# Hybrid GLA and short-convolution layer on eight cores: second pass's x tiles in the memory of the norm weights, keys transposed by DMA, a new order, and an end without GpSimd

### Which function is being tuned?

```python
h = rmsnorm(x, norm_gain)
q, k, v, g_gla, gk_lr, u, b_gate, c_gate, g_conv = split(h @ w_in)        # 1024 -> 3600
gk = log_sigmoid(gk_lr @ w_gk_up + b_gk) / 16                             # decay, per key channel
S_t = diag(exp(gk_t)) S_{t-1} + k_t^T v_t;  o_t = q_t S_t                 # 4 heads, dk 64, dv 128
o = rmsnorm(o, gla_norm_gain) * silu(g_gla)
yc = b_gate * conv3(c_gate * u) * silu(g_conv)                            # 512 channels
y = rmsnorm(x + concat(o, yc) @ w_out, final_norm_gain)
# outputs: y of prompt and sample, last S and last two rows of c_gate * u of each sequence
```

### Which lines change?

Five things change together, and the plan is made anew from them.

- `fg_sb` and `ng_sb` (the two norm weights, 128x1024 f32 each) become pools of one buffer that are used twice: the third and fourth x tile of the second pass are loaded into them first, and the norm weights after that. The second pass's x work is stated ahead of the first pass's other operations.
- In passes two to four the keys are transposed by DMA into `kz`, not by TensorE and a copy; in the first pass TensorE transposes them still. `kz` loses its zero halves.
- The state products use half-wide weights that write the two halves of the partitions, for two chunks in one bank; all four states of a pass are computed ahead of the chunks' attention, with six buffers for their bf16 copies (two before).
- The plan assumes traced landing times for the first transfers, nothing on the queue before 12 us, and 600 KB for an x tile. The last pass's x loads for the residual are planned 20 instead of 14 us ahead, and the sample's x at 74 us.
- In the last tile two products by the norm weight go from GpSimd to VectorE.

```diff
+    DMA_BEGIN = 12.0
...
-    dma_free = [0.0]
+    dma_free = [self.DMA_BEGIN]
...
-    if o.bytes:
+    if o.land:
+        o.fin = o.land
+    elif o.bytes:
         dma_free[0] = max(dma_free[0], now + dur) + o.bytes / self.RATE
...
-    KZ = pool("kz", 1, [128, 4, 2, 2, 128], BF16)
+    KZ = pool("kz", 1, [128, 4, 2, 128], BF16)
...
-    SBF = pool("Sbf", 2, [128, 2, 128], BF16)
+    SBF = pool("Sbf", 6, [128, 2, 128], BF16)
...
-    fgb = one("fg_sb", [128, D], F32)
-    ngb = one("ng_sb", [128, D], F32)
+    FG, NG = pool("fg_sb", 1, [128, D], F32), pool("ng_sb", 1, [128, D], F32)
+    fgb, ngb = FG.new(), NG.new()
...
-    dma("sp", lambda e: e.dma_start(out=fgb.t[:], in_=fg_d), fgb.slot, [], [fgb.r], 72, 512 * KB, rel=72.0)
-    dma("sp", lambda e: e.dma_start(out=ngb.t[:], in_=ng_d), ngb.slot, [], [ngb.r], 100, 512 * KB, rel=95.0)
...
+def load_norms():
+    dma("sp", lambda e: e.dma_start(out=fgb.t[:], in_=fg_d), _Late(fgb), [], [fgb.r], 72, 512 * KB, rel=72.0, after=x_ops[7:8])
+    dma("sp", lambda e: e.dma_start(out=ngb.t[:], in_=ng_d), _Late(ngb), [], [ngb.r], 100, 512 * KB, rel=95.0)
...
-    xb = X.new()
+    xb = (home or X).new()
...
-    xb = x_load(r0 + t * 128, kl if i else 0.1 * t, kl if i else 0.0)
+    xb = x_load(r0 + t * 128, kl if i else 0.1 * t, kl if i else 0.0, {2: NG, 3: FG}.get(t) if i == 1 else None)
...
-    op("pool", lambda e, q=q: e.tensor_tensor(out=xb.t[:, Q[q]], in0=xb.t[:, Q[q]], in1=fgb.t[:, Q[q]], op=ALU.mult), 0.65,
+    op("dve", lambda e, q=q: e.tensor_tensor(out=xb.t[:, Q[q]], in0=xb.t[:, Q[q]], in1=fgb.t[:, Q[q]], op=ALU.mult), 0.4,
...
+    if i < 1:
...
+    else:
+        for p in range(2):
+            dma("sp", lambda e, p=p: e.dma_start(out=kz.t[:, :, p, :], in_=kt[p].t[:], transpose=True), _Tslot(kz, p),
+                [kt[p].r], [kz.R[p]], p0 + 8, 512 * KB)
...
+    sus = [PS.new(), PS.new()]
+    for s2 in range(2):
+        op("pe", lambda e, s2=s2: [e.matmul(out=sus[s2].t[hh * 64:(hh + 1) * 64, b * 256 + p * 128:b * 256 + (p + 1) * 128],
+                                            lhsT=kz.t[:, 2 * s2 + b, p, hh * 64:(hh + 1) * 64],
+                                            rhs=vts_[2 * s2 + b].t[:, (2 * p + hh) * 128:(2 * p + hh + 1) * 128],
+                                            start=True, stop=True, skip_group_check=True) for b in range(2) for p in range(2) for hh in range(2)],
+           0.163 + 0.225 + 0.095, kz.R + [vts_[2 * s2].r, vts_[2 * s2 + 1].r], [sus[s2].r], p0 + 23)
...
-    op("pe", lambda e, su=su, c=c, v=v: [e.matmul(out=su.t[:, p * 128:(p + 1) * 128], lhsT=kz.t[:, c, p, hh, :],
-                                                  rhs=v.t[:, (2 * p + hh) * 128:(2 * p + hh + 1) * 128],
-                                                  start=(hh == 0), stop=(hh == 1)) for p in range(2) for hh in range(2)],
-       0.39, [kz.r, v.r], [su.r], kc_ + 1)
...
-    xb = x_load(SEQ, base - 22, base - 22)
+    xb = x_load(SEQ, 74.0, 74.0)
...
     load_weights()
+    hT1 = item_x(1, 86.0)
+    load_norms()
     for i in range(4):
-        item(i, 12.0 + 74.0 * i, i == 3, hT0 if i == 0 else item_x(i, 12.0 + 74.0 * i))
+        item(i, 12.0 + 74.0 * i, i == 3, [hT0, hT1][i] if i < 2 else item_x(i, 12.0 + 74.0 * i))
```

More of the change, by code:

```diff
@@ L126 @@
     __slots__ = ("eng", "alts", "reads", "writes", "key", "deps", "succ", "bytes", "n", "out",
-                 "ready", "left", "fin", "start", "bufs", "seq", "fill", "dslot", "rel", "after", "ev", "wts", "port")
+                 "ready", "left", "fin", "start", "bufs", "seq", "fill", "dslot", "land", "rel", "after", "ev", "wts", "port")
 class _Eng:
@@ L159, in __init__, with add @@
         self.out_events = []
-    def add(self, alts, reads=(), writes=(), key=0.0, bytes=0, n=1, out=False, fill=False, rel=0.0, after=(), soft=0.0):
+    def add(self, alts, reads=(), writes=(), key=0.0, bytes=0, n=1, out=False, fill=False, rel=0.0, after=(), soft=0.0, land=None):
         o = _Op()
+        o.land = land
         o.alts = alts
@@ L512, in build_program, with dma @@
         gg = prm_t[:, PO_GG:PO_GG + 1]
-        def dma(q, fn, dst, reads, writes, key, nbytes, n=1, out=False, cost=0.5, rel=0.0, after=()):
-            o = P.add({q: (fn, cost)}, reads, writes, key, bytes=nbytes, n=n, out=out, rel=rel, after=after)
+        def dma(q, fn, dst, reads, writes, key, nbytes, n=1, out=False, cost=0.5, rel=0.0, after=(), land=None):
+            o = P.add({q: (fn, cost)}, reads, writes, key, bytes=nbytes, n=n, out=out, rel=rel, after=after, land=land)
             o.dslot = dst
@@ L533, in load_const @@
         def load_const():
-            dma("act", lambda e: e.dma_start(out=idp.t[:], in_=idp_d), idp.slot, [], [idf.r, prm.r], -1, 84 * KB)
+            dma("act", lambda e: e.dma_start(out=idp.t[:], in_=idp_d), idp.slot, [], [idf.r, prm.r], -1, 84 * KB, land=7.0)
             op("dve", lambda e: e.tensor_copy(out=ident, in_=idf.t), 0.16, [idf.r], [R_id], -1)
-            dma("sp", lambda e: e.dma_start(out=fgb.t[:], in_=fg_d), fgb.slot, [], [fgb.r], 72, 512 * KB, rel=72.0)
-            dma("sp", lambda e: e.dma_start(out=ngb.t[:], in_=ng_d), ngb.slot, [], [ngb.r], 100, 512 * KB, rel=95.0)
             warm = one("warm", [128, 2], F32, 2)
@@ L548, in load_const @@
             op("dve", lambda e: e.memset(rms.t[:, 0:128:LS], 0.0), 0.1, [], [rms.r], 20)
-            for s in KZ.slots:
-                KZ.inits.append(op("dve", lambda e, s=s: e.memset(s.t[:], 0.0), 1.76, [], [_Res()], 6, soft=17.0))
             for b in (qps, kTs, vts):
                 op("dve", lambda e, b=b: e.memset(b.t[:], 0.0), 0.45, [], [b.r], 25)
+        def load_norms():
+            dma("sp", lambda e: e.dma_start(out=fgb.t[:], in_=fg_d), _Late(fgb), [], [fgb.r], 72, 512 * KB, rel=72.0, after=x_ops[7:8])
+            dma("sp", lambda e: e.dma_start(out=ngb.t[:], in_=ng_d), _Late(ngb), [], [ngb.r], 100, 512 * KB, rel=95.0)
         def load_weights():
@@ L562, in load_weights @@
                     dma("pool", lambda e: e.dma_start(out=w_lr_bf[:].rearrange("p k n -> p (k n)"), in_=w_lr_d), B_wlr.slot,
-                        [], [B_wlr.r], key, 128 * KB, cost=0.65)
+                        [], [B_wlr.r], key, 128 * KB, cost=0.65, land=5.6)
                 elif c == "v":
@@ L576, in build_program, with x_load @@
         x_ops = []
-        def x_load(r0, key, rel=0.0):
-            xb = X.new()
+        def x_load(r0, key, rel=0.0, home=None):
+            xb = (home or X).new()
             early = 512 <= r0 < 1024 and key < 60
-            x_ops.append(dma("pool" if early else "sp", lambda e: e.dma_start(out=xb.t[:], in_=x_all[r0:r0 + 128, :]), _Late(xb), [], [xb.r], key, 512 * KB,
-                             rel=0.0 if early else rel, cost=0.65 if early else 0.5, after=x_ops[0:1] if early else ()))
+            x_ops.append(dma("pool" if early else "sp", lambda e: e.dma_start(out=xb.t[:], in_=x_all[r0:r0 + 128, :]), _Late(xb), [], [xb.r], key, 600 * KB,
+                             land=(7.4, 9.0, 11.5, 13.5)[r0 // 128] if r0 < 512 and key < 1 else None, rel=0.0 if early else rel, cost=0.65 if early else 0.5, after=x_ops[0:1] if early else ()))
             return xb
@@ L664, in out_mm, with out_tile @@
                 op("pe", mm, 0.163 + (hi - lo) * (n / 2400.0 + 0.0025), m_res + res + [B_wout[hf].r], [bank.r], key, fill)
-        def out_tile(lhs, parts, m_res, rows, r0, key, fill=False, xb=None, port_free=False):
-            xb = xb or x_load(r0, key - 14, key - 14)
+        def out_tile(lhs, parts, m_res, rows, r0, key, fill=False, xb=None, port_free=False, lead=14):
+            xb = xb or x_load(r0, key - lead, key - lead)
             for hf in range(2):
@@ L806, in item, with trv @@
                        [bank.r, ebq[p].r], [qp[p].r], p0 + 10 + 2 * p)
[L807 to L818, removed]
+            kz = KZ.new(2)
+            if i < 1:
+                tr = PS.new()
+                def trv():
+                    return tr.t[:].bitcast(BF16).rearrange("p (c q n) -> p c q n", c=4, q=2)
+                op("pe", lambda e: [e.transpose(out=trv()[:, c, p, :], in_=kt[p].t[:, c * 128:(c + 1) * 128], identity=ident)
+                                    for c in range(4) for p in range(2)], 0.61, [kt[0].r, kt[1].r, R_id], [tr.r], p0 + 12)
+                any_op({"act": (lambda e: e.copy(out=kz.t[:], in_=trv()), 1.0),
+                        "dve": (lambda e: e.tensor_copy(out=kz.t[:], in_=trv()), 0.8)}, [tr.r], kz.R, p0 + 12)
+            else:
+                for p in range(2):
+                    dma("sp", lambda e, p=p: e.dma_start(out=kz.t[:, :, p, :], in_=kt[p].t[:], transpose=True), _Tslot(kz, p),
+                        [kt[p].r], [kz.R[p]], p0 + 8, 512 * KB)
             vts_ = []
@@ new lines, in item @@
+            befores = []
+            for c in range(4):
+                su, so = sus[c // 2], (c % 2) * 256
+                S0, S0b = state["S"], state["Sb"]
+                befores.append(S0b)
```

(30 more changed lines are left out.)

### What does the profiler show before the change?

How to read it: one execution, slowest core, us unless ns; L and a number is a source line. 1 busy time by engine, 2 the same in 40 slices (tenths; PEclk the granted TensorE clock), 3 DMA queues, 4 the chain that set the end, 5 groups by cost and what they waited for, 6 DMA issues and landing times.

```text
span 317.7 us, 6115 instructions; the slowest of 8 cores (315.5 to 317.7 us)
## 1 busy us (share of the span) xinstructions
PE 295.1 (93%) x1890; PEld 150.0 (47%) x1890; DVE 226.9 (71%) x371; ACT 189.7 (60%) x414; POOL 97.2 (31%) x103
## 2 busy tenths in 40 slices
PE   0499999999998999999999899999999999999991
PEld 0374445554463455654443354555444445554451
DVE  3558746896669849897968583889963845787664
ACT  2637536754595678667417957787408856564245
POOL 1994001131580021243027232242105040332053
PEclk9999999999999999999999999999999999999998
DMA  6999999998234014258784942741553111000625
GB/s 158 202 171 158 166 163 168 231 177 231 85 131 135 0 43 160 61 142 186 188 163 125 306 124 84 198 127 45 140 117 134 66 66 68 2 1 19 221 82 228
DMA packets 28879, 41.87 MB, mean 132 GB/s; under 512 B 10088, under 2 KB 18928, under 8 KB 28464
## 3 DMA queue, kind: packets, MB, share of 16 engines
q1 hardware_dynamic: 23808, 29.37, 30.9%
q0 software_dynamic: 4752, 11.77, 21.6%
q10 hardware_dynamic: 288, 0.35, 0.4%
HBM read 38.10 MB, written 10.95 MB: 154 GB/s over the span
## 4 chain that ended last, share of the span: by engine, by line
PE 87%; DMA 7%; DVE 2%; issue 2%; POOLq 1%; ACT 0%; another core or an unknown queue 0%; POOL 0%; DVEq 0%; ACTq 0%; SPq 0%
PE ps L652 49%; PE ps L662 17%; PE ps L822 8%; DMA X<-x_all 4%; DMA w_in_bf<-w_in_l 3%; PE ps L1009 2%; PE ps L648 2%; PE ps L882 1%; PE ps L845 1%; PE ps L889 1%; PE ps L878 1%; PE ps L837 1%; PE ps L628 1%; PE ps L747 1%; PE ps L1164 1%
## 5 line engine op out<-in xcount | busy, mean ns | idle before, releaser
L652 PE MATMUL ps<-hT,w_in_bf 128*128 128x512 bf16 x752 | 172.0, 379 | 1.6 <-ACT f L767 1.0
L652 PEld LDWEIGHTS ps<-hT,w_in_bf 128*128 128x128 bf16 x752 | 71.5, 98 | 83.2 <-issue 4.9
L682 POOL TENSOR_TENSOR X<-X,fg_sb 128x1024 f32<-128x1024 f32 x14 | 34.2, 2449 | 79.8 <-ACT xs L587 67.5
L587 ACT ACTIVATE xs<-X 128x1024 bf16<-128x1024 f32 x31 | 32.6, 1051 | 30.9 <-DVE X L671 23.3
L639 ACT ACTIVATE f<-ps 128x512 f32<-128x512 f32 (+1 forms) x34 | 19.6, 581 | 31.9 <-PE ps L652 25.4
L671 DVE TENSOR_TENSOR X<-ps,X 128x512 f32<-128x512 f32 x28 | 18.6, 686 | 24.1 <-PE ps L662 18.8
L662 PE MATMUL ps<-w_out_bf,mixC 128*128 128x512 bf16 (+1 forms) x136 | 34.8, 366 | 0.0
L662 PE MATMUL ps<-w_out_bf,mixG 128*128 128x512 bf16 (+1 forms) x136 | 33.2, 366 | 0.6 <-DMA w_out_bf<-w_out_l 0.6
L822 PE MATMUL ps<-w_v_bf,hT 128*128 128x512 bf16 x128 | 29.4, 379 | 0.6 <-DVE ATm L841 0.6
L640 ACT ACTIVATE f<-f 128x512 f32<-128x512 f32 (+1 forms) x34 | 20.9, 617 | 1.7
L641 ACT ACTIVATE f<-f 128x512 f32<-128x512 f32 (+1 forms) x34 | 20.9, 614 | 1.2
(11 more groups left out here) (177 smaller groups left out, 444.8 us busy)
## 6 DMA issues: line engine op xcount, KB each, us to landing
X<-x_all SPq DMA_DIRECT2D x23, 512.0 KB, 4.9
y<-X SPq DMA_DIRECT2D x14, 512.0 KB, 2.8
w_in_bf<-w_in_l POOLq DMA_DIRECT2D x24, 256.0 KB, 21.2
X<-x_all POOLq DMA_DIRECT2D x4, 512.0 KB, 25.6
w_out_bf<-w_out_l POOLq DMA_DIRECT2D x2, 1024.0 KB, 48.8
X<-gla_in SPq DMA_DIRECT2D x8, 256.0 KB, 4.6
gla_s<-X SPq DMA_DIRECT2D x8, 256.0 KB, 3.7
w_v_bf<-w_v_l POOLq DMA_DIRECT2D x1, 1024.0 KB, 23.2
```

What stands on the lines that cost most here:

```text
L587: op("act", lambda e: e.activation(out=junk.t[:], in_=src.t[:], func=AF.Square, accum_out=st.t[:, 0:1]), 1.15, [src.r], [junk.r, st.r], ke ...
L652: op("pe", lambda e: [e.matmul(out=bank.t[:], lhsT=w_in_bf[:, c, kc, :], rhs=hT.t[:, kc, :], start=(kc == 0), stop=(kc == KC - 1)) for kc ...
L682: op("pool", lambda e: e.tensor_tensor(out=xb.t[:], in0=xb.t[:], in1=fgb.t[:], op=ALU.mult), 2.4, [xb.r, fgb.r], [xb.r], key + 2, fill)
```

### What were the times without the change?

| what | value |
|---|---|
| time, median of 3 runs | 322.3 us (321.22 to 376.88) |
| profiled execution: its time | 319.36 us |
| profiled execution: span of its slowest core | 317.7 us (all cores 315.5 to 317.7) |
| granted TensorE clock, both dies | 0.996 and 0.995 of full |
| TensorE matmul busy | 295.1 us, 93% |
| VectorE, ScalarE, GpSimd busy | 71%, 60%, 31% |
| the chain that ended last, by engine | TensorE 87%, DMA 7%, VectorE 2%, issue 2% |
| TensorE's waits for other engines and DMA, sum | 15.6 us |
| DMA transposes of x (8), median from issue to landing | 3.7 us |

### What happened to the run time?

Faster: a run takes 1.4% less time than it did.

| | before | changed |
|---|---|---|
| median of the runs | 321.76 us (319.54 to 376.88) | 316.4 us (315.76 to 316.72) |
| ratio, 95% interval | | 0.9864 [0.9825, 0.9904] |
| span of the slowest core in the profiled execution | 317.7 us | 314.8 us |
| TensorE matmul busy, that core | 295.1 us | 293.2 us |
| VectorE, ScalarE, GpSimd busy | 71%, 60%, 31% | 72%, 60%, 27% |

The kernel is 1.4% faster, inside the range and within the 2%; 316.4 us and the ratio together make it 4.4 us. The run of 376.88 us is one of a disturbed die: it is in the median before, and not in the ratio.

A forecast was written before the change was run, and what follows sets the result against it. The prediction took TensorE to bound the kernel nearly everywhere; about 3 us of work, 0.5 us of waits and at most 0.2 us at the end gave 2.5 to 4 us off 322.3 us: 318.7 us, range 313.5 to 322.5 us.

The forecast's parts named there:

- within the 2%: Whole kernel: the changed time lies within 2% of the time before; chance 0.71.
- TensorE bounds the kernel: Nearly everywhere, busy 295.1 of 317.7 us; time can come only from TensorE work removed, its waits, and the two ends.
- The sum: Whole kernel: work, waits and end together take 2.5 to 4 us off 322.3 us, about 1%.
- work term: TensorE: 24 key transposes leave, 1.8 us or somewhat less; half-wide state products save 1.4 to 2 us; together about 3 us.
- wait term: TensorE's 15.6 us of waits: better order and second-pass x tiles needing no freed buffer may save 0.5 us together.
- The end: Last tile: moving GpSimd's two products to VectorE saves 0.2 us at most, and may cost as much by delaying VectorE.
- The way to the other side: Late key transposes, or x loads held behind them, dry TensorE 3 us in each of three passes: about 328 us.

### Why was the prediction right, and where a term was off?

**The main cause.** The gain of 1.4% comes from the keys: the kernel before with only the part on the keys (transposes of passes two to four by DMA, half-wide state products ahead of the chunks) and with the last pass's residual x loads stated 20 instead of 14 us ahead measured a ratio of 0.9867 [0.9832, 0.9902]; the whole change measured 0.9864 [0.9825, 0.9904]. The other parts add nothing that these intervals can show. Within the keys, most is the DMA transposes: with the transposes back on TensorE, and half-wide products and early states kept, the stretch from TensorE's first to its last matmul was 299.5 us, against 296.3 us with DMA transposes and 300.5 us before, and the ratio was 1.0008 [0.998, 1.0036]. DMA transposes without the half-wide products were not tried.

**TensorE bounds the kernel, so time comes from its work and its waits: right.** All of the gain is between TensorE's first and last matmul, 300.5 us before and 296.5 us after (mean of the cores). Up to the first matmul it is 9.5 and 9.3 us, behind the last 6.8 and 7.3 us.

**The sum, 2.5 to 4 us off: 4.4 us were measured.** The forecast was close partly by luck: between TensorE's first and last matmul (mean of the cores) its work term was 0.7 us too large and its wait term 1.2 us too small.

**The work, forecast at 3 us less: right in kind, a little too large.** TensorE's busy time fell by 2.3 us in the mean of the cores (1.9 us on the core of the page). The forecast took the transposes from a group's busy time, 1.8 us, and the rows did fall as far or farther (transposes 2.4 to 0.6 us, state products 6.2 to 2.7 us); but such a time holds tails that the next operation hides. Read from one start to the next, a group of eight transposes cost 0.45 us, so 1.35 us for three, where 1.8 us was forecast. The state products cost 3.6 us before in this measure (16 groups of 0.22 us) and 2.4 us after (three of 0.57 us, two of 0.35 us): 1.2 us less, where 1.4 to 2 us was forecast.

**The waits, forecast at 0.5 us: the term that was mis-sized, and put to the wrong part.** In the changed kernel TensorE's idle between its first and last matmul fell by 1.7 us, from 5.7 to 4.1 us. With keys and earlier residual loads alone, it fell to 3.2 us: 2.5 us, by the keys and not by the x homes. Taking back the DMA transposes alone (half-wide products kept) cost 2.7 us of time (0.6 us of it outside the slowest core's span), and in the trace 1.2 us of busy time and 2.0 us of idle between the first and the last matmul; the waits that came back were for ScalarE's first step of the decay, 2.1 us at the start of the third pass, which the kernel with DMA transposes does not have. The five kernels with transposes of keys on TensorE all wait there, 0.9 to 2.1 us in the mean of the cores; the five with DMA transposes wait 0.2 us or not at all. The copy of the transposed keys, which goes away with them, is not what stood in ScalarE's way there: the copies are at 102 and 182 us, the waits at 170 to 172.5 us, behind an output tile that ScalarE scaled. The two plans give TensorE another order and other buffers at that place. Why the scheduler does so was not tried, so this part of the gain belongs to the plan that came with the transposes as much as to them.

**The x homes (two x tiles of the second pass in the memory of the norm weights).** With them alone the second pass's first projection did begin at 77.85 us instead of 97.70 us, but the ratio was 0.9989 [0.9953, 1.0025]. TensorE had other work in that stretch anyway: its idle time was 5.6 us, against 5.7 us before. Without the keys, homes, plan and end together took 0.5% off (0.9947 [0.9923, 0.9971]); with the keys they took nothing more that can be measured. So the gains of the parts do not add; why was not followed wait by wait. One cause is in the traces: the order by landing times made the start no better, with 3.0 us of waits for transposed tiles there on the slowest core, against 1.5 us with the keys and the earlier loads alone (1.7 against 0.2 us in the mean of the cores, from 13 us on).

**The end, forecast at 0.2 us at most either way: right.** With the keys, the earlier loads and the two products on GpSimd or on VectorE the ratio is 0.9867 or 0.9865. In the whole change the time behind the last matmul grew by 0.5 us, from 6.8 to 7.3 us.

**The way to the other side, transposes that hold back x loads: did not come, but a relative of it did.** The forecast named 3 us of dry TensorE in each of three passes as the way to a slower kernel. The key transposes land 2.5 us after their issue (median in the changed kernel), and none of TensorE's waits ends with one. With the keys alone, however, the last residual x load stood behind a store that waited for ScalarE, and was issued only at 300.72 us, while TensorE's last matmul ended at 306.88 us; the time behind the last matmul grew from 6.8 to 9.8 us and took about half of the gain back, to a ratio of 0.9934. Stating these loads 20 us ahead, and nothing else, moved the issue to 293.70 us, the time behind the last matmul to 7.0 us and the ratio to 0.9867. So that line of the plan, which looks like a side matter in the change, is worth 0.7%, some 2 us, beside the keys; in the kernel before, among the plan's other assumptions and without the keys, it took nothing off the time (1.0006 [0.9972, 1.004]), though 1.0 us off the slowest core's span: the time outside the span grew by 1.4 us.

### What carries over to other kernels?

Where one engine bounds, split the span into "before its first, between, and after its last instruction" over all cores: a part of a change whose gain in the middle is lost at the end then shows at once. Count removed work from one start to the next, not by a group's busy time. When the bounding engine gets faster, look at which loads of the end sit in a queue behind a store that waits; and do not add up gains of parts that were measured alone. Where a scheduler orders each variant anew, look where the changed waits stand before you give them to the part that was changed.

### What did the runs show of the hardware?

Half-wide state products cost less than estimated (2.7 us for 64, where 4.2 to 4.8 us was the estimate). Two operations of eight in a row took 0.57 us from their start to the next operation's, 36 ns for a product; one operation of eight alone took 0.35 us, 43 ns for a product; a full-wide operation of four took 0.23 us, 58 ns for one (timeline of TensorE, changed kernel and kernel before):

```profile
114.43 0.64 PE L839 MATMUL ps<-vt,kz 128*64 128x128 bf16 x16
115.00 1.90 PE L656 MATMUL ps<-hT,w_in_bf 128*128 128x512 bf16 x8
```

```profile
49.46 0.41 PE L839 MATMUL ps<-vt,kz 128*64 128x128 bf16 x8
49.81 0.40 PE L895 MATMUL ps<-ATm,vt 128*128 128x128 bf16 x4
```

```profile
61.23 0.39 PE L845 MATMUL ps<-vt,kz 128*128 128x128 bf16 x4
61.46 0.81 PE L652 MATMUL ps<-hT,w_in_bf 128*128 128x512 bf16 x3
```

The Trainium skill, "TensorEngine Tiling (Array Packing)", section Theoretical Speedup, gives up to 2x where a dimension is 64 or less; the trace agrees as far as 1.6x (58 over 36 ns) for two operations in a row, and 1.3x (58 over 43 ns) for one.

A DMA issue behind a store that waits goes out late, though it needs nothing of that store: SyncE's queue stood 5.6 us for ScalarE, and the 512 KB load behind the store was issued at 300.27 us instead of 293.56 us.
